# Hybrid decoder layer on eight cores: the queries' projection moved to the front of the kernel

### What is the reference?

```python
proj = x @ p['w_in']                       # 1024 x 5128
glu, qkv, og, beta_raw, dec_raw, g_a, g_b = jnp.split(proj, IN_OFFSETS, axis=-1)
u = glu[..., :CONV_CH] * jax.nn.sigmoid(glu[..., CONV_CH:])
cv, conv_new = causal_dwconv(conv_hist, u, p['w_dw'])            # 31 taps
br_a = jax.nn.silu(layer_norm(cv + p['b_dw'], ...)) @ p['w_conv_out']
qkv, qkv_new = causal_dwconv(qkv_hist, qkv, p['w_short'])        # 4 taps
q, k, v = jnp.split(jax.nn.silu(qkv), (DN_QK, 2 * DN_QK), axis=-1)
q = l2_norm(q) * DN_DK ** -0.5 ;  k = l2_norm(k)
o, s_new = gated_delta_rule(q, k, v, beta, logdecay, s0)         # 8 chunks of 64 tokens
br_b = (rms_norm(o) * jax.nn.silu(og)) @ p['w_dn_out']
mixed = jax.nn.sigmoid(g_a) * br_a + jax.nn.sigmoid(g_b) * br_b
h = layer_norm(DEEPNORM_ALPHA * x + mixed @ p['w_o'])
h = layer_norm(DEEPNORM_ALPHA * h + cross_attention(h, mem) @ p['w_xo'])
y = layer_norm(DEEPNORM_ALPHA * h + jnp.square(jax.nn.relu(h @ p['w_ff1'])) @ p['w_ff2'])
```

### Which lines change?

- `q` becomes the first item. The core's own tokens are loaded by themselves (512 KB) instead of copied out of `x`, followed by the queries' weights: two halves of slot 0 (512 KB each) and slot 1 (1 MB). Only then come the first keys' half, `wbd`, and `x`. The keys' and values' weights sit two slots further on.
- Four warm-up products instead of seven, at the start of the item list rather than in `k0`.
- `PLAN` has four more slices of filler behind `("bd", 0, 2)`, as many as `q` has. From there on the delta rule's stages find their old window slices, and behind the windows the items stand four slices further on. Behind `("cvs", 0, 1)` there are two slices instead of four.
- The memory tokens are loaded ahead of `og` instead of `glu`; their high part is made at `("gb", 4)`, and their low part in two pieces instead of four. The four extra ring buffers join at later slots. The bank of `qn` counts as read from `q_root` on.

```diff
-WARM_UP = 7
+WARM_UP = 4
...
-ITEMS = [(f"k{h}", 4) for h in range(HEADS)] + [(f"v{h}", 4) for h in range(HEADS)] + [("q", 4)] \
+ITEMS = [("q", 4)] + [(f"k{h}", 4) for h in range(HEADS)] + [(f"v{h}", 4) for h in range(HEADS)] \
...
-JOINS = {FIRST_SLOT["gb"] + 2: 5, FIRST_SLOT["gb"] + 3: 4, FIRST_SLOT["branch_delta"]: 6, FIRST_SLOT["branch_delta"] + 1: 7}
+JOINS = {FIRST_SLOT["mk0"]: 5, FIRST_SLOT["mk1"]: 4, FIRST_SLOT["branch_delta"] + 1: 6, FIRST_SLOT["mv1"]: 7}
...
+HALVED = FIRST_SLOT["k0"]
...
-PLAN = [("bd", 0, 2), 7, ("bdT", 0, 1), 4, ...
+PLAN = [("bd", 0, 2), 4, 7, ("bdT", 0, 1), 4, ...
...
-PLAN += [("on", 0, 1), 1, ("cvn", 0, 1), 1, ("cvs", 0, 1), 4, ("cvz", 0, 1), ("onz", 0, 1)]
+PLAN += [("on", 0, 1), 1, ("cvn", 0, 1), 1, ("cvs", 0, 1), 2, ("cvz", 0, 1), ("onz", 0, 1)]
...
-           "sku": (("sstate_new", 1),), "kt": (("kth", 1),), "sc": (("att_exp", 1),)}
+           "sku": (("sstate_new", 1),), "qn": (("q_root", 1),), "kt": (("kth", 1),), "sc": (("att_exp", 1),)}
...
-    MEM_PARTS = 4
+    MEM_PARTS = 2
...
-        half_of_first(0)
-        load(wbd[:], A["wbd"], "wbd_loaded")
+        load(xown[:], A["xT"][:, :, WINDOW - P:WINDOW], "own_loaded")
+        half_of(0, 0, "own_loaded")
+        half_of(0, 1, f"w_loaded{BUFFER[0]}")
+        load_w(1)
+        half_of(HALVED, 0, "first_loaded")
+        load(wbd[:], A["wbd"], "first_loaded")
         load(x[:, 0:2], A["xT"][:, 0:2], "x_loaded0")
         for i in range(1, 4):
             load(x[:, 2 * i:2 * i + 2], A["xT"][:, 2 * i:2 * i + 2], f"x_loaded{i}")
-        half_of_first(1)
+        half_of(HALVED, 1, "par_loaded")
         load(par[:], A["par"], "par_loaded")
         load(qhist[:], A["qhist"], "par_loaded")
         load(cst[:], A["cst"], "const_loaded")
-        load_w(1)
+        load_w(3)
         load(u[:, :, UP:UP + CH], A["chist"], "const_loaded")
         load(ss[:], A["sdelta"], "const_loaded")
-        for s in range(2, RING):
-            load_w(s)
...
-        later("glu", memory_tokens)
+        later("og", memory_tokens)
...
             if n == 0:
-
-                pe.wait_ge(S("consts"), 4)
-                for _ in range(WARM_UP):
-                    product(bank("kt", 2), ones_1, ones[:].rearrange("p i c -> p (i c)"))
-                pe.wait_ge(S("wbd_loaded"), 16)
+                pe.wait_ge(S("first_loaded"), 32)
                 for pair in range(2):
                     gates_of(pair)
...
         def filler():
+            pe.wait_ge(S("consts"), 4)
+            for _ in range(WARM_UP):
+                product(bank("kt", 2), ones_1, ones[:].rearrange("p i c -> p (i c)"))
             for i, (name, _) in enumerate(ITEMS):
...
                 A_(x_hi[:, 2 * i:2 * i + 2], x[:, 2 * i:2 * i + 2, 0:2 * SPAN], ACT.Copy).then_inc(S("x_hi"), 1)
+                if i == 1:
+                    evacuate("q")
...
-            own(V.tensor_copy(xown[:, two], x[:, two, WINDOW - P:WINDOW]))
```

More of the change, by code:

```diff
@@ L102 @@
     _queue.append(BUFFER[-1])
-LOADS = [BUFFER[1:s + 1].count(BUFFER[s]) for s in range(SLOTS)]
+HALVED = FIRST_SLOT["k0"]
+LOADS = [sum(BUFFER[r] == BUFFER[s] for r in range(s + 1) if r != HALVED) for s in range(SLOTS)]
 BEFORE = [max((r for r in range(s) if BUFFER[r] == BUFFER[s]), default=None) for s in range(SLOTS)]
@@ L137 @@
 LOW_ON_VECTOR = list(range(len(WINDOWS))) + list(range(len(WINDOWS) + 5, DENSE + SLOTS - FF_SLOT0))
-PLAN = [("bd", 0, 2), 7, ("bdT", 0, 1), 4, ("bdS", 0, 1), 5, 7, ("kt", 0, 4), 2, ("kt", 4, 5), 3, ("kf", 0, 3), 2, ("kf", 3, 5),
+PLAN = [("bd", 0, 2), 4, 7, ("bdT", 0, 1), 4, ("bdS", 0, 1), 5, 7, ("kt", 0, 4), 2, ("kt", 4, 5), 3, ("kf", 0, 3), 2, ("kf", 3, 5),
         ("gg", 0, 1), 4, ("grow", 0, 4), 3, ("grow", 4, 6), 1, ("kk", 0, 2), 1, ("kk", 2, 5), 4, ("abc", 0, 3), 1, ("abc", 3, 5), 1,
@@ L512, in load, with half_of @@
             sp_q.dma_start(dst, src).then_inc(S(sem), 16)
-        def half_of_first(i):
-            cols = ring[0][:].rearrange("p (k c) -> p k c", c=2 * P)[:, :, i * P:(i + 1) * P]
-            load(cols, A["w"][0].rearrange("p (k c) -> p k c", c=2 * P)[:, :, i * P:(i + 1) * P], ("first_loaded", "par_loaded")[i])
-        half_of_first(0)
-        load(wbd[:], A["wbd"], "wbd_loaded")
+        def half_of(s, i, sem):
+            cols = ring[BUFFER[s]][:].rearrange("p (k c) -> p k c", c=2 * P)[:, :, i * P:(i + 1) * P]
+            load(cols, A["w"][s].rearrange("p (k c) -> p k c", c=2 * P)[:, :, i * P:(i + 1) * P], sem)
+        load(xown[:], A["xT"][:, :, WINDOW - P:WINDOW], "own_loaded")
[4 more added lines that the diff above has]
+        load(wbd[:], A["wbd"], "first_loaded")
         load(x[:, 0:2], A["xT"][:, 0:2], "x_loaded0")
@@ L735, in four_blocks @@
                 s = FIRST_SLOT[name] + j // 2
-                w_ready(s)
+                if (name, j) == ("q", 0):
+                    pe.wait_ge(S("own_loaded"), 32)
+                else:
+                    w_ready(s)
                 w = cols_slot(s)[:, :, (j % 2) * P:(j % 2 + 1) * P]
@@ L1424, in high_part @@
             slot, w, _, high = split_chunk(n)
-            act.wait_ge(*(((S("first_loaded"), 16), (S("par_loaded"), 48))[n] if slot == 0 else buffer_loaded(slot)))
+            act.wait_ge(*(((S("first_loaded"), 32), (S("par_loaded"), 48))[n] if slot == HALVED else buffer_loaded(slot)))
             A_(high, w, ACT.Copy).then_inc(S("w_hi"), 1)
@@ L1468, in filler @@
                         high_part(n)
+                    if (name, j) == ("gb", 4):
+                        act.wait_ge(S("y2"), LAST)
+                        act.wait_ge(S("mem_loaded"), 16)
+                        A_(mem_hi[:], mem[:], ACT.Copy).then_inc(S("mem_hi"), 1)
                     if (name, j) == ("ff1", 5):
@@ L1477, in filler @@
                         yield
[L1478 to L1486, removed]
+                if name != "q":
+                    evacuate(name)
+                yield
         def taken_by(stage):
@@ L2216 @@
         off += width
-    w = [_cols_slots(part[n]) for n in ("k", "v", "q", "glu_gate", "glu", "og")]
+    w = [_cols_slots(part[n]) for n in ("q", "k", "v", "glu_gate", "glu", "og")]
     mem_slots = _cols_slots(mkv)
```

### What did one profiled run look like?

The page is one execution under the profiler, slowest core; times in us unless marked ns, Lnnn a source line. Parts: engine busy times, 40 slices in busy tenths (PEclk is TensorE's granted clock), DMA queues, the critical chain, the costliest instruction groups (busy, mean ns, idle before and its releaser), DMA issues.

```text
span 395.0 us, 7940 instructions; the slowest of 8 cores (391.9 to 395.0 us)
## 1 busy us (share of the span) xinstructions
PE 377.9 (96%) x3226; PEld 288.1 (73%) x3226; DVE 232.9 (59%) x426; ACT 197.1 (50%) x344; POOL 96.5 (24%) x119
## 2 busy tenths in 40 slices
PE   8899999999998799999999999999999999999992
PEld 3699999999936498579997365656873776677761
DVE  1668969746673503553354430555148899998954
ACT  2529488646873466003463230433137597776821
POOL 3000000019799999904200000070000000000000
PEclk9999999999999969999999999999999999999998
DMA  6983330785772354663199999993789999999961
GB/s 154 308 286 115 107 108 2 198 289 183 246 260 108 110 158 164 214 212 108 47 309 323 346 335 275 292 315 124 254 259 305 321 331 343 316 328 346 352 72 30
DMA packets 18084, 88.43 MB, mean 224 GB/s; under 512 B 4416, under 2 KB 6720, under 8 KB 8064
## 3 DMA queue, kind: packets, MB, share of 16 engines
q1 hardware_dynamic: 18048, 87.92, 69.4%
HBM read 86.67 MB, written 1.24 MB: 223 GB/s over the span
## 4 chain that ended last, share of the span: by engine, by line
PE 72%; DVE 11%; ACT 6%; issue 3%; DMA 3%; SPq 3%; DVEq 0%; ACTq 0%
PE bank L785 33%; PE bank L924 15%; PE bank L748 9%; PE bank L740 9%; PE bank L754 4%; DMA state_sample<-sdelta 3%; SPq L512 3%; DVE ring_lo L1738 3%; ACT keys_by_token L1517 1%; ACT ff_hi L1426 1%; ACT a_in L1558 1%; ACT h L1444 1%; DVE state L2030 1%; DVE values L1767 1%; PE bank L1310 1%
## 5 line engine op out<-in xcount | busy, mean ns | idle before, releaser
L1738 DVE TENSOR_TENSOR ring_lo<-ring,ff_hi 128x2048 fp32r<-128x2048 f32 x28 | 63.4, 2287 | 6.4 <-ACT ff_hi L1426 6.3
L1426 ACT ACTIVATE ff_hi<-ring 128x2048 fp32r<-128x2048 f32 x28 | 53.2, 1912 | 9.2 <-PE bank L785 8.1
L1426 ACT ACTIVATE w_hi<-ring 128x1024 fp32r<-128x1024 f32 x24 | 24.9, 1053 | 38.7 <-PE bank L785 25.1
L1738 DVE TENSOR_TENSOR ring_lo<-ring,w_hi 128x1024 fp32r<-128x1024 f32 x19 | 25.4, 1348 | 23.0 <-ACT w_hi L1426 22.8
L785 PE MATMUL bank<-x_hi,w_hi 128*128 128x260 f32 x128 | 37.1, 290 | 0.0
L785 PE MATMUL bank<-x_hi,ring_lo 128*128 128x260 f32 x128 | 36.2, 283 | 0.0
L785 PE MATMUL bank<-x_lo,w_hi 128*128 128x260 f32 x128 | 36.1, 282 | 0.0
L623 POOL TENSOR_TENSOR conv_out<-conv_out,conv_tap 128x408 f32<-128x408 f32 x30 | 31.7, 1058 | 2.4
L740 PE MATMUL bank<-x_own,ring 128*128 128x96 f32 (+1 forms) x256 | 30.4, 276 | 0.0
L740 PEld LDWEIGHTS bank<-x_own,ring 128*128 128x128 f32 x256 | 29.5, 192 | 0.2
L619 POOL TENSOR_TENSOR conv_tap<-u,par 128x408 f32<-128x408 f32 x30 | 27.1, 903 | 0.0
(11 more groups left out here) (339 smaller groups left out, 857.5 us busy)
## 6 DMA issues: line engine op xcount, KB each, us to landing
ring<-w SPq DMA_DIRECT2D x75, 1024.0 KB, 7.6
x<-xT SPq DMA_DIRECT2D x4, 544.0 KB, 10.3
ring<-w SPq DMA_DIRECT2D x2, 512.0 KB, 9.6
mem<-memT SPq DMA_DIRECT2D x1, 1024.0 KB, 11.9
cache_k<-kT SPq DMA_DIRECT2D x1, 1024.0 KB, 15.4
cache_v<-v SPq DMA_DIRECT2D x1, 1024.0 KB, 17.8
consts<-cst SPq DMA_DIRECT2D x1, 412.0 KB, 8.7
g<-g SPq DMA_DIRECT2D x1, 288.0 KB
```

Of the source, the lines that this page charges most:

```text
L1426: A_(high, w, ACT.Copy).then_inc(S("w_hi"), 1)
L1738: TT(low, w, high.bitcast(f32), sub).then_inc(low_made(n)[0], 1)
```

### How fast was the old version?

| | value |
|---|---|
| time, median of 3 runs | 396.57 us (395.92 to 397.12) |
| time of the profiled execution | 396.79 us |
| its span on the slowest core (core 6) | 395.0 us |
| spans of the other seven cores | 391.9 to 393.2 us |
| mean granted TensorE clock, core 6 / others | 0.987 / 0.993 to 0.997 |
| busy on core 6: PE, DVE, ACT, POOL | 377.9, 232.9, 197.1, 96.5 us |
| moved by DMA | 88.43 MB |

### What was predicted before the run?

The prediction took TensorE to bound the kernel almost everywhere and the load queue to bound the start. Keys near 9 us later against 7.6 us saved left plus 1.4, so 396.6 + 1.4 = 398.0 us, range 395.0 to 400.6.

### Faster or slower?

New time over old: 1.0117, so slower.

The changed kernel takes 401.04 us (400.12 to 402.56, 6 runs) against 396.48 us (395.92 to 397.12, 6 runs) before: ratio 1.0117, with a 95% interval of 1.009 to 1.0145. It is slower by about 4.6 us. The profiled execution took 402.56 us, with a span of 400.8 us on its slowest core; it is the longest of the six, whose spans are 397.0 us on the mean of all cores (397.7 in the profiled one, 392.8 before).

A forecast was written before the change was run, and what follows sets the result against it.

The forecast's parts named there:

- the start's term: Ahead of the keys: 2.5 MB of loads delay them 7.6 to 10.6 us, likeliest near 9, against 7.6 saved: plus 1.4 us.
- the middle: Delta rule: same number of filler slices, only of later items; no gain allowed, a fraction of a microsecond either way.
- the queries' 7.6 us: Middle of the kernel: the queries, a quarter of their group's 30.4 us, leave it, saving 7.6 us of TensorE's work.
- a dropped warm-up saves nothing: Start: the warm-up products that go were in a wait, so dropping them saves nothing.
- the small pieces: Start: three of the loads ahead are in pieces of 512 bytes, so the delay is likeliest near 9 us.
- its three rates: Load queue at the start: 2.5 MB take 7.6 us at 330 GB/s, 8.8 at 285, 10.6 at 235.
- the memory tokens' larger low parts: Between state updates: a fraction of a microsecond either way.
- The other side of the forecast: Shifted filler spares every core core 6's clock drop (about 2.5 us), loads at 330 GB/s: 394.1 us; faster by over 0.3%: 0.21.

### Why was the prediction wrong?

The forecast was 398.0 us with a range of 395.0 to 400.6; the kernel took 401.04 us, outside it. The direction was right; the start's term was too small, and the middle, put at nothing, cost as well.

**What was right.** The kernel was said to be bound by its loads at the start and by TensorE elsewhere; the queries' 7.6 us were said to leave the middle, and 2.5 MB of loads ahead of the keys to cost more than that. So it was: on the mean of eight cores the keys' and values' last product starts at 79.20 us instead of 68.46, 10.74 us later, for 7.6 us of work put in front. That a dropped warm-up saves nothing also held: with seven warm-up products again the changed kernel took 401.02 us (1.0138 of before, against 1.0117; the intervals overlap).

**The step that was mis-sized: the start.** It was put at 9 us later against 7.6 saved, a loss of 1.4 us, from 2.5 MB at 285 GB/s. Measured: 10.74 later, a loss of 3.1 us. With 1 MB of those loads left out (and two heads' queries wrong for it), all the keys' work came 3.3 to 3.9 us earlier and the kernel took 396.43 us (1.0023 of before), so a slot of 1024 KB (1.05 million bytes) costs what 270 to 315 GB/s make of it. 2.5 such slots are 2.62 million bytes, which the prediction took for 2.5 million (0.4 us too little), and at that rate take 8.3 to 9.7 us; x's first quarter was in fact 9.66 us later. Part of this is the form of the loads: with one of the slots loaded in rows of 8 KB instead of two halves in pieces of 512 bytes, x came 1.2 us earlier, the keys ended 1.65 us earlier, and the kernel took 399.09 us (1.0054 of before). The remaining 1.1 us between x and the end of the keys comes behind it: later quarters of x (the last is 10.0 us later), and a clock at half speed between 7 and 25 us on five of eight cores, where before there was none; on one core eight products for beta and decay took 1.71 and 1.92 us instead of 1.07. From the first split of x to the last product of keys and values, the two cores whose clock was low behind x took 60.1 and 61.1 us, the other six 58.4 to 59.9, and all eight before 58.1 to 58.8; how much of this is the clock and how much the later loads was not separated. The prediction had named the small pieces and still took the middle of its three rates; it had left the clock at the start out.

**The step that failed: the middle.** It was said that the delta rule meets the same number of filler slices, only of later items, that no gain is to be allowed there, and only a fraction of a microsecond either way for the memory tokens' larger low parts. A kernel with only this part of the change (queries and start as before, the later items four slices on, the memory tokens' low part in two pieces, other join slots) took 397.97 us, 1.0058 of before (1.0038 to 1.0078): 2.3 us by itself. The number of slices was the wrong thing to count. The memory items moved two chunks of the delta rule sooner, and with them the low part of the memory tokens that VectorE makes between state updates. GpSimd's low part of the weights did not move along: it comes behind the convolution, which ended at 163.5 us before (core 0) and ends at 165.6 to 168.0 us now. Before, GpSimd was through with it at 168.7 us when VectorE's last piece began at 170.8 (the same core). Now the two meet. On four of eight cores that piece took 3.1 to 3.4 us instead of 1.2, and TensorE waited 1.9 to 2.2 us ahead of its first memory product; on three of them the clock then fell and cost 1.6 us more.

The four that waited began this piece 2.38 to 2.68 us behind GpSimd's first low part, which takes 2.33 to 2.34 us, and so behind the start of its second; three of the others began it at 2.29 to 2.32 us, ahead of the second, and lost nothing. Half of the cores lost nothing or only a fall of the clock. As the slowest of eight cores is the time, such a loss counts more in the time than on the mean: in the profiled executions the slowest span grew by 5.8 us, the mean one by 4.9. In the kernel with only the later items moved, three cores waited like this, and three others, the slowest among them, lost 2.1 to 4.2 us to a fall of the clock some 20 us earlier, a loss that two of the eight cores had before the change as well. So the meeting of the two engines is shown as a cause in the traces, and its share in the 2.3 us is not. Making the low part in one piece removed the loss behind the first memory product but not the one ahead of it, and the kernel stayed at 400.63 us (1.0142 of before); which part of the shift (the memory products' place, the shorter gate slices in the delta rule, the two pieces) carries how much was not settled.

**The other side of the forecast.** The way to a faster kernel was to be that the shifted filler spares every core the drop of the clock that one core had, put at 2.5 us. It was two cores: another fell to 0.57 from 138 to 142 us. And it cost less: the middle took 147.4 us on the one and 146.5 on the other, against 145.5 on the rest. The opposite of the hope came: four of eight cores had such a fall in the middle (three in the first memory products, one ahead of them), and five had one at the start, where none had before.

**The main cause** of the 4.6 us is thus double: the 2.5 MB of loads in front of the keys, 3.1 us on the mean core (10.74 us later for 7.6 us of work), and the move of the later items, 1.8 us on the mean core (a middle of 140.0 us where 138.2 were due) and 2.3 us of the time when made alone. The kernel with only the later items moved is 2.3 us over before and, on the same chip, 2.7 to 3.1 us under kernels with the whole change and a trifle altered (400.63 and 401.02 us), so start and move cost about the same.

**Why the queries were not free to take out.** With the queries in front and the delta rule's stages back at their old distance to the gates, by cutting four slices of filler, the kernel took 407.86 us (1.0283), with one wait of 5.7 us for the delta rule's compact matrix and a low clock behind it. The 7.6 us of queries in the middle had also been cover for that chain. The shift of the later items was needed to keep the cover, and brought its own cost.

### What carries over to other kernels?

Moving work into a wait at the start pays only if its own loads take less queue time than the work takes on the engine; here 2.5 MB (x came 9.7 us later) carried 7.6 us of products, so every core was bound to lose; with 1.5 MB they were not (keys and values 6.9 us later). Price such a move with the rate of the queue at that place and in that form of load, and with what stands behind x, not with its best rate. And when filler is shifted along a chain, compare who produces for whom at the new meeting points, and the engines that share work there, not the number of slices; on eight cores, give such a meeting point slack for the slowest.

### What did the runs show of the hardware that was not expected?

- **Pieces of 512 bytes.** 1 MB loaded in two halves of 512-byte pieces instead of one load in rows of 8 KB held up x by 1.2 us, at a queue that was busy either way. The Trainium skill's page "DMA: Bandwidth & Descriptors", section "Specifications", gives 512 bytes as the least transfer for line rate; here the two loads in pieces of just that size were slower than the one in rows of 8 KB. No run tells whether the size of the pieces or the number of loads does it.
- **A gap inside a row of equal products.** In the kernel before, TensorE waited 1.7 us on every core for the normalized queries before it could reuse their bank. The change frees that bank earlier, and the wait is gone (with the queries in front but the rest of the change, this rule too, taken back it was there again, 1.1 to 1.7 us), but a gap of 0.6 to 1.3 us came at nearly the same place, up to 2.0 us in the other kernels with that bank rule, in the middle of a bank's small products, where the profile names nothing that was waited for. Core 4 of the changed kernel:

```profile
147.63 2.06 PE L928 MATMUL bank<-inverse_t,keys_by_token 64*64 64x64 f32 x60 [1.34 <-issue]
```

  It comes after 76 of 136 products. What causes it stays open; no run tested it. Several of the clock's falls come right behind it. It also goes with the middle's waits: in the kernel with slot 0 loaded whole, the five cores with a gap of at most 0.6 us had a middle of 137.8 to 138.1 us, the three with 1.36 to 1.64 us one of 140.1 to 140.2, with no fall of the clock.
- **The clock falls on some cores only.** The same program had it on some cores and not on others, in both kernels, in the rows looked at behind a short idle time of TensorE: with only the later items moved, one core was busy for 0.12 us of the 2 us from 142 to 144, then ran at these clocks (the third number from the end of each row):

```profile
142.00:144.00 2.00, 0.12 (x6) 0.00 (x0) 1.93 (x3) 1.02 (x1) 1.92 (x3) 1.00 0.00 0
144.00:146.00 2.00, 1.99 (x62) 1.91 (x63) 0.17 (x1) 0.74 (x1) 1.92 (x3) 0.76 0.03 8
146.00:148.00 2.00, 2.00 (x15) 1.88 (x17) 0.00 (x0) 0.67 (x2) 1.92 (x3) 0.50 0.00 0
```

  A fall costs a core about 2.1 us of the middle: in this same kernel 147.3 and 147.4 us on the two cores with one from 144 to 150 us, 145.2 on the two with none. The core above, whose clock stayed low until 152 us, took 149.4. A wait ahead of the first memory product costs as much as one fall, so the length of the middle alone doesn't tell the two apart.
